# Delta rule's inverse: masked level copies on GpSimd, the second orientation by TensorE turns and ScalarE copies, and one key item moved ahead of a modulation sum

## The edit

The second product of each level and its subtraction are gone; after each level Tt is turned by TensorE and copied to Tn by ScalarE (step N, the form that TI had). GpSimd makes the masked copies of levels 1 to 6; its pooling sums move behind them. K15 moves ahead of A7, and POOL from before H5 to after H6.

```diff
-  ... TI VR L1 K7 KROW W0 K8 M1 VROW L2 K9 M2 TAILS L3 S K10 M3 A4
-  H0 K11 L4 M4 H1 A5 H2 L5 K12 M5 A6 H3 K13 H4 L6 K14 M6 POOL H5 UA A7 K15 H6 UB UC ...
+  ... TI VR L1 K7 KROW W0 K8 M1 VROW N1 L2 K9 M2 TAILS N2 L3 S K10 M3 N3 A4 H0 K11 L4 M4
+  N4 H1 A5 H2 L5 K12 M5 N5 A6 H3 K13 H4 L6 K14 M6 H5 UA K15 A7 H6 POOL UB UC ...
 # TensorE (ScalarE's part likewise: T{s}{n} copied to Tn)
-            def dn_first():
+            def dn_turn(s):
                 for n in range(TT):
-                    pe.wait_ge(sem("Tt"), n + 1)
-                    b = opened(f"T0{n}", 4 + n)
+                    pe.wait_ge(sem("Tt"), TT * s + n + 1)
+                    b = opened(f"T{s}{n}", 4 + n)
                     for h in range(GH):
                         last = pe.transpose(b[:, h * P:(h + 1) * P], Tt[:, n, h, :], ident[:, :])
 # TensorE, dn_outer
-                    if s < 6:
-                        b = opened(f"Pn{s}{n}", 4 + n)
-                        for h in range(GH):
-                            last = mm(b[:, h * P:(h + 1) * P], Tt[:, n, h, :], P1[:, n, h, :])
-                        closed(last, f"Pn{s}{n}")
 # VectorE, outer; level(1, n) at the end of dn_products is gone too
-                    if s < 6:
-                        inc(level(s + 1, n), "BT")
-                    freed(tt(Tt[:, n, :, :], ..., ALU.subtract)
-                          if s == 6 else after_turn(s, n, b), f"Pt{s}{n}")
+                    freed(tt(Tt[:, n, :, :], ..., ALU.subtract), f"Pt{s}{n}")
-                    if s < 6:
-                        bn = full(v, f"Pn{s}{n}")
-                        freed(tt(Tn[:, n, :, :], ..., ALU.subtract), f"Pn{s}{n}")
 # GpSimd
+            def level(s):
+                for n in range(TT):
+                    if s == 1:
+                        g.wait_ge(sem("Tt"), n + 1)
+                    else:
+                        full(g, f"P1{s - 1}{n}")
+                    g.tensor_tensor(BT[:, n, :, :], MT[:, n, :, :], lvl[:, s, :].unsqueeze(1).to_broadcast([P, GH, P]),
+                                    ALU.mult).then_inc(sem("BT"), 1)
+            level(1)
+            level(2)
             # stores of the key rows
+            spread_query(5)
+            level(3)
             # stores of the value rows
+            spread_query(6)
+            level(4)
+            spread_query(7)
+            level(5)
+            level(6)
+            for c in range(PCH):
+                pooling(c)
```

More of the change, by code:

```diff
@@ L75, in build @@
     stream = [("ada", i) for i in range(2 * D // IW)]
[L86 to L89, removed]
+    ORDER = ("W1 W2 QS W7 K0 CEXT W8 K1 QSUM W9 K2 QNORM W10 CONV BA AB W3 DSUM K3 W4 DNORM KSUM K4 GN W5 K5 GC KNORM "
+             "GBC KR ROWS KK W6 K6 TI VR L1 K7 KROW W0 K8 M1 VROW N1 L2 K9 M2 TAILS N2 L3 S K10 M3 N3 A4 H0 K11 L4 M4 "
+             "N4 H1 A5 H2 L5 K12 M5 N5 A6 H3 K13 H4 L6 K14 M6 H5 UA K15 A7 H6 POOL UB UC H7 UD A8 HE OWN A9 DMAX DEXP "
+             "V0 XA V1 XB V2 XC V3 XD V4 MX V5 V6 MW0 V7 VE MD MW1").split()
     ORDER = [(st.rstrip("0123456789"), int("0" + st.lstrip("ABCDEFGHIJKLMNOPQRSTUVWXYZ"))) for st in ORDER]
@@ L622, in dn_products @@
                         closed(last, f"kk{w}{h2}")
-            def dn_first():
+            def dn_turn(s):
                 for n in range(TT):
-                    pe.wait_ge(sem("Tt"), n + 1)
-                    b = opened(f"T0{n}", 4 + n)
+                    pe.wait_ge(sem("Tt"), TT * s + n + 1)
+                    b = opened(f"T{s}{n}", 4 + n)
                     for h in range(GH):
                         last = pe.transpose(b[:, h * P:(h + 1) * P], Tt[:, n, h, :], ident[:, :])
-                    closed(last, f"T0{n}")
+                    closed(last, f"T{s}{n}")
             def dn_inner(s):
@@ L818, in _ @@
                 "GN": lambda _: dn_heads(), "GC": lambda _: dn_cumulate(), "GBC": lambda _: dn_spread(),
-                "ROWS": lambda _: dn_rows(), "KK": lambda _: dn_products(), "TI": lambda _: dn_first(),
+                "ROWS": lambda _: dn_rows(), "KK": lambda _: dn_products(), "TI": dn_turn, "N": dn_turn,
                 "L": dn_inner, "M": dn_outer, "TAILS": lambda _: tails(), "POOL": lambda _: pool_maps(),
@@ L1116, in outer @@
                     b = full(v, f"Pt{s}{n}")
-                    if s < 6:
-                        inc(level(s + 1, n), "BT")
-                    freed(tt(Tt[:, n, :, :], Tt[:, n, :, :], b[:, :].rearrange("p (h i) -> p h i", h=GH), ALU.subtract)
-                          if s == 6 else after_turn(s, n, b), f"Pt{s}{n}")
+                    freed(tt(Tt[:, n, :, :], Tt[:, n, :, :], b[:, :].rearrange("p (h i) -> p h i", h=GH), ALU.subtract),
+                          f"Pt{s}{n}")
                     v.wait_ge(bank_free[6 + n], frees_at(f"Pt{s}{n}"))
                     v.sem_inc(sem("Tt"), 1)
-                    if s < 6:
-                        bn = full(v, f"Pn{s}{n}")
[L1125 to L1133, removed]
             def paged(ap):
@@ L1274, in dn_products @@
                     v.wait_ge(sem("Tt"), n + 1)
-                for n in range(TT):
-                    inc(level(1, n), "BT")
             def dn_values(_):
@@ L1701, in decay_matrices, with dn_turn @@
                 a.sem_inc(sem("ebc"), 1)
-            def dn_first(_):
+            def dn_turn(s):
                 for n in range(TT):
-                    b = full(a, f"T0{n}")
-                    freed(a.activation(Tn[:, n, :, :], b[:, :].rearrange("p (h i) -> p h i", h=GH), ACT.Copy), f"T0{n}")
-                    a.wait_ge(bank_free[4 + n], frees_at(f"T0{n}"))
+                    b = full(a, f"T{s}{n}")
+                    freed(a.activation(Tn[:, n, :, :], b[:, :].rearrange("p (h i) -> p h i", h=GH), ACT.Copy), f"T{s}{n}")
+                    a.wait_ge(bank_free[4 + n], frees_at(f"T{s}{n}"))
                     a.sem_inc(sem("Tn"), 1)
@@ L1776, in _ @@
                 "KROW": k_rows, "VROW": v_rows, "TAILS": tails, "CONV": conv_gates, "AB": decays,
-                "GC": chunk_decays, "GBC": decay_matrices, "TI": dn_first, "L": dn_inner, "UA": dn_values,
+                "GC": chunk_decays, "GBC": decay_matrices, "TI": dn_turn, "N": dn_turn, "L": dn_inner, "UA": dn_values,
                 "XC": out_squares, "XD": out_roots, "S": lambda _: att_exp(0), "H": att_head, "A": ada_rows,
@@ L1950, in add_back, with pooling @@
                 step(g.tensor_tensor(dst[:, d:T], src[:, d:T], src[:, 0:T - d], ALU.add))
-            for c in range(PCH):
+            def pooling(c):
                 src, at = proj[:, c, 0:T], 0
@@ L1965, in _ @@
                             step(g.tensor_tensor(pdT[r, c, 0:T], pdT[r, c, 0:T], proj[r, c, 0:T], ALU.subtract))
+            level(1)
+            level(2)
+            g.wait_ge(sem("k_rows"), 2)
+            for r in range(TT):
+                g.dma_start(k_prompt[0, 0, r * P:(r + 1) * P].rearrange("t h d -> t (h d)"), stg[:, r, :])\
+                 .then_inc(sem("krow_out"), 16)
+            spread_query(5)
+            level(3)
+            g.wait_ge(sem("v_rows"), 2)
+            for r in range(TT):
+                store(v_prompt[0, 0, r * P:(r + 1) * P].rearrange("t h d -> t (h d)"), vnat[:, r, :])
+            g.wait_ge(sem("k_rows8"), 1)
+            g.wait_ge(sem("v_rows8"), 1)
+            store(k_sample[0, :, 0].rearrange("q h d -> q (h d)"), nat8[:, 1, :])
+            store(v_sample[0, :, 0].rearrange("q h d -> q (h d)"), nat8[:, 2, :])
+            spread_query(6)
+            level(4)
+            g.wait_ge(sem("proj_out"), out_count(PCH - 1))
+            g.wait_ge(sem("rcnt_made"), 1)
+            g.wait_ge(sem("cT_made"), 1)
+            spread_query(7)
[3 more added lines that the diff above has]
+                pooling(c)
             g.sem_inc(sem("pool_prompt_done"), 1)
-            spread_query(6)
             g.wait_ge(sem("tails"), 3)
@@ L1971, in _ @@
                 g.dma_start(dst, src).then_inc(sem("tails_out"), 16)
-            spread_query(7)
             g.wait_ge(sem("max_diag"), 1)
```

## The computation

```python
decay = jnp.where(incl, jnp.exp(jnp.where(incl, diff, 0.0)), 0.0)
M = jnp.where(strict, jnp.einsum('bhnid,bhnjd->bhnij', kbeta, k) * decay, 0.0)
A = M + jnp.eye(C, dtype=M.dtype)
rhs = jnp.concatenate([v * beta[..., None], kbeta * jnp.exp(gcum)[..., None]], axis=-1)
sol = lax.linalg.triangular_solve(A, rhs, left_side=True, lower=True, unit_diagonal=True)
```

## Baseline

| | before |
|---|---|
| median of 3 runs | 587.96 us (581.58 to 591.18) |
| profiled execution / its span | 581.73 us / 580.0 us |
| TensorE busy | 526.3 us, 91% |
| VectorE busy | 349.9 us, 60% |
| ScalarE busy | 164.3 us, 28% |
| GpSimd busy | 53.9 us, 9% |
| chain that ended last | PE 64%, DVE 23%, DMA 5%, ACT 3%, issue 3% |
| key item on VectorE, product and reduction | 2274 ns and 2286 ns each, 16 of each |
| window 150 to 180 us | VectorE 28.66 busy of 30.00, DMA share 0.65 |
| window 200 to 240 us | VectorE 34.20 busy of 40.00, DMA share 0.63 and 0.81 |

### Its profile

The page is one execution under the profiler, slowest core; times in us unless marked ns, Lnnn a source line. Parts: engine busy times, 40 slices in busy tenths (PEclk is TensorE's granted clock), DMA queues, the critical chain, the costliest instruction groups (busy, mean ns, idle before and its releaser), DMA issues.

```text
span 580.0 us, 10245 instructions
## 1 busy us (share of the span) xinstructions
PE 526.3 (91%) x3943; PEld 441.2 (76%) x3943; DVE 349.9 (60%) x550; ACT 164.3 (28%) x233; POOL 53.9 (9%) x125
## 2 busy tenths in 40 slices
PE   6979999897897879898789589999999999999996
PEld 4557766674787767675554059889999999999996
DVE  2632579476998979944744537477646664645531
ACT  3301113611133222211000225256343434333430
POOL 6800000000106600000101000000000000000000
PEclk7889998997999999989989899999999999999999
DMA  9996585286088658533739998496655555455201
GB/s 292 320 324 203 162 254 191 73 216 201 20 264 265 186 182 289 182 111 118 246 124 386 382 353 284 153 291 214 217 188 176 173 191 174 154 191 162 84 8 33
DMA packets 98919, 116.53 MB, mean 201 GB/s; under 512 B 6301, under 2 KB 81262, under 8 KB 98854
## 3 DMA queue, kind: packets, MB, share of 16 engines
q1 hardware_dynamic: 93218, 104.42, 56.2%
q10 hardware_dynamic: 3908, 7.42, 3.5%
q0 software_dynamic: 1744, 4.04, 2.6%
HBM read 113.04 MB, written 2.99 MB: 200 GB/s over the span
## 4 chain that ended last, share of the span: by engine, by line
PE 64%; DVE 23%; DMA 5%; ACT 3%; issue 3%; ACTq 1%; DVEq 0%
PE bank L336 61%; DVE prod L942 5%; DVE s_all L1062 5%; DVE mats L942 3%; DMA ring<-in_ada_w_dram 2%; DMA ring<-in_w_out_dram 2%; DVE BTP L942 2%; DVE cv L1170 1%; DMA ring<-in_cache_v_dram 1%; PE bank L387 1%; PE bank L373 1%; PE bank L544 1%; DVE w_ab L942 0%; DVE cv L1172 0%; PE bank L909 0%
## 5 line engine op out<-in xcount | busy, mean ns | idle before, releaser
L336 PE MATMUL bank<-a_hi,w_part 128*128 128x264 f32 x832 | 152.1, 284 | 0.7 <-DVE a_lo L1507 0.7
L942 DVE TENSOR_TENSOR w_part<-ring,w_part 128x2048 fp32r<-128x2048 f32 (+1 forms) x38 | 84.8, 2236 | 83.0 <-ACT w_part L1751 83.0
L336 PEld LDWEIGHTS bank<-a_hi,w_part 128*128 128x128 f32 x832 | 128.7, 188 | 1.0 <-issue 0.9
L336 PE MATMUL bank<-a_lo,w_part 128*128 128x264 f32 x416 | 117.9, 283 | 0.0
L1751 ACT ACTIVATE w_part<-ring 128x2048 fp32r<-128x2048 f32 (+1 forms) x38 | 70.9, 1870 | 85.9 <-PE bank L336 75.1
L336 PE MATMUL bank<-hT,ring 128*128 128x264 f32 x352 | 83.2, 395 | 1.8 <-ACT proj L1598 1.8
L336 PEld LDWEIGHTS bank<-hT,ring 128*128 128x128 f32 x352 | 66.9, 193 | 15.7 <-issue 4.2
L336 PEld LDWEIGHTS bank<-a_lo,w_part 128*128 128x128 f32 x416 | 78.4, 189 | 0.1
L336 PE MATMUL bank<-hid_hi,w_part 128*128 128x264 f32 x352 | 64.9, 285 | 0.0
L336 PEld LDWEIGHTS bank<-hid_hi,w_part 128*128 128x128 f32 x352 | 54.5, 188 | 0.1
L336 PEld LDWEIGHTS bank<-ident 128*128 128x128 f32 x344 | 44.6, 209 | 9.6 <-issue 5.3
(11 more groups left out here) (333 smaller groups left out, 563.4 us busy)
## 6 DMA issues: line engine op xcount, KB each, us to landing
ring<-in_ada_w_dram SPq DMA_DIRECT2D x24, 1024.0 KB, 7.1
ring<-in_cache_k_dram SPq DMA_DIRECT2D x64, 256.0 KB, 3.6
ring<-in_w_in_dram SPq DMA_DIRECT2D x11, 1024.0 KB, 5.4
ring<-in_w_gate_dram SPq DMA_DIRECT2D x11, 1024.0 KB, 5.4
ring<-in_w_up_dram SPq DMA_DIRECT2D x11, 1024.0 KB, 5.5
ring<-in_cache_v_dram SPq DMA_DIRECT2D x40, 256.0 KB, 4.2
ring<-in_w_down_dram SPq DMA_DIRECT2D x8, 1024.0 KB, 5.2
ring<-in_cache_v_dram ACTq DMA_DIRECT2D x24, 256.0 KB, 5.0
```

The source lines that it names most:

```text
L336: return pe.matmul(out, lhsT, rhs, start=start, stop=stop, skip_group_check=True)
L942: return v.tensor_tensor(out, a, b_, op)
```

## On the chip

Slower: a run takes 0.77% more time than it did.

The changed kernel took 587.9 us (median of 12 runs, 585.58 to 593.03) against 583.68 us for the kernel before, run beside it (12 runs): ratio 1.0077, 95% interval 1.0052 to 1.0103. It is about 4 us slower, where 6 to 7 us less had been forecast.

A forecast was written before the change was run, and what follows sets the result against it. VectorE was taken to bound the kernel from 150 to 245 us. Of about 15.4 us taken from it some 4 survive, plus 2 to 3 us at the end: 6 to 7 us of 588, so 581 us, range 572 to 589.

The forecast's parts named there:

- The wait of about 4 us behind N3, and again behind N5: VectorE waits about 4 us behind each turn after levels 3 and 5, more than the 3.1 us each level saves.
- GpSimd's copies, hidden behind the key items: Masked copies moved to GpSimd, estimated at 1.3 to 1.5 us each, hidden behind VectorE's key items.
- Of 15.4 us some 4 surviving to K14: Up to the key item of level 6: of about 15.4 us taken from VectorE, some 4 us remain as gain.
- the 15.4 us taken from VectorE: Twelve masked copies (8.6 us) and ten of 22 subtractions (6.8 us) leave VectorE.
- the delays at A5 and the first scores: Level 4's turn delays the sum where VectorE already waits 3.42 us; about 2 us more lost at the first scores.
- K15 ahead of A7, for a further 2 to 3 us: The last key item fills VectorE's wait of 3.53 us before the last modulation sum; a further 2 to 3 us gained.
- The pooling's product, moved behind head 6: Pooling on TensorE, moved from before head 5: its delay costs head 6 about what head 5 gains.
- the slower side: GpSimd's copies slow VectorE's key items through shared memory, eating all the gain: 594 us; slower by over 2%, chance 0.04.

## Afterwards

### Why the prediction was wrong

**The main cause of the loss: the modulation sums stand behind the turns.** The new order puts the turns of the inverse behind levels 3 and 5 (N3 and N5) ahead of the modulation sums A4 and A6 on TensorE. A turn waits for VectorE's subtractions, and VectorE's next step is the sum's reduction, so the two engines wait for each other in turn. Before, A4's and A6's reductions followed without idle time; after, VectorE idled 5.19 and 5.38 us ahead of them. With the two sums put back ahead of the turns, and nothing else changed, the kernel took 581.7 us instead of 587.9, and 0.39% less than the kernel before (interval 0.02% to 0.76%) instead of 0.77% more. With fillers that kept the clock up and the order as changed, it took 585.8 us, still above the kernel before. The prediction had named this wait and its mechanism and counted about 8 us for it. It was on the wrong side because three terms of its sum failed: the size of these waits, and two that it put at nothing, the collisions of GpSimd's copies with VectorE and the fillers of head 6.

**The wait of about 4 us behind N3, and again behind N5.** It was 5.19 and 5.38 us, 2.6 us more in the two places together. The prediction took TensorE's durations from the kernel before, at full clock. But while it waited TensorE idled 4.83 us ahead of N3, and the granted clock averaged 0.83 from 190 to 200 us and 0.85 from 220 to 230 (1.00 before), so N3 took 1.97 us, A4's matmuls 2.52 and A6's 3.23, where at full clock they take 1.04, 1.93 and 1.93. With fillers that bridged most of the gaps, each of the two waits was 4.11 us in the one profiled run, at full clock: the prediction's about 4. What it left out was the clock. That kernel took 585.8 us, 2.1 less than the change alone, a difference that is not clear of noise. The Trainium skill, "TensorE: Matmul & The Clock Gate", section "What's actually happening", says that a gate passes part of the clock's pulses, by how busy the engine has been; the trace agrees that the clock fell where TensorE had idled.

**GpSimd's copies, hidden behind the key items.** The prediction estimated 1.3 to 1.5 us for a copy on GpSimd and counted no cost on VectorE. The copies' own time was a little under that: level 3's pair took 2.50 us, 1.25 each. That they cost VectorE nothing was wrong. The timelines of GpSimd and of VectorE in the kernel after:

```profile
157.96 3.38 POOL L1919 TENSOR_TENSOR BTP<-mats,lvl 128x512 f32<-128x512 f32 x1 [0.63 <-DVE mats L938]
163.43 4.54 POOL L1919 TENSOR_TENSOR BTP<-mats,lvl 128x512 f32<-128x512 f32 x2 [2.09 <-PE bank L336]
...
177.91 2.50 POOL L1919 TENSOR_TENSOR BTP<-mats,lvl 128x512 f32<-128x512 f32 x2 [7.90 <-PE bank L336]
```

```profile
156.24 1.64 DVE L938 TENSOR_TENSOR mats<-ident,BTP 128x512 f32<-128x512 f32 x1
157.91 2.29 DVE L938 TENSOR_TENSOR prod<-ring,qb 128x2048 f32<-128x2048 f32 x1
...
163.45 3.39 DVE L938 TENSOR_TENSOR prod<-ring,qb 128x2048 f32<-128x2048 f32 x1 [0.21 <-DVE nat L1042]
```

One engine stands while the other works: the copy that began at 157.96, just behind a key product, ended 1.14 us after it (161.34 against 160.20), and the product that began at 163.45, just behind a copy, took 3.39 us instead of 2.29. The subtraction at 156.24 ran beside another copy and took 1.64 us for 0.69. With one small operation at 208.85 (1.07 us for 0.29) and three beside the pooling, which now runs from 224 us (1.0 us together), these add up to about 3.9 us on VectorE. The Trainium skill, "SBUF — State Buffer", section "SBUF: two separate sides", says that VectorE, in an operation with two inputs in SBUF or in a two-port mode, and GpSimd take a shared pair of ports as an exclusive lock for a whole instruction. The trace agrees with these numbers. These collisions are not what made the change lose: with the sums put back ahead of the turns some 3.4 us of them remain and the kernel is no slower than before, and with the copies put back on VectorE, where they fall into its waits, the kernel took 588.8 us. But they are the largest term that the sum put at nothing; what they cost in time by themselves no run shows.

**Of 15.4 us some 4 surviving to K14.** The prediction set the 15.4 us taken from VectorE against the two waits and the delays at A5 and the first scores. The saving on VectorE was real. But by the end of level 6, right behind K14, the profiled kernel was 3.0 us behind (248.04 against 245.02). VectorE's waits for TensorE up to there had grown by 15.3 us: 5.19 and 5.38 before A4 and A6, 1.6 more before A5, 2.35 more before the first scores, 0.8 before level 4's subtractions. With the 3.9 us of collisions that makes 19.2 us against 15.4, a loss of 3.8, within a microsecond of what the profiles show. The delays at A5 and at the first scores were about as forecast.

**K15 ahead of A7, for a further 2 to 3 us.** From the end of level 6 to the copy of the state the profiled kernel took 21.07 us, before 20.17. K15, the last key item on VectorE, did fill the wait before A7's reduction (3.53 us became 0.85). But head 6 had 18 filler products on TensorE, matmuls without use that keep the engine busy, sized to run beside K15. With K15 ahead of them they held TensorE after the probabilities were ready, and VectorE waited 3.47 us. The prediction counted neither these fillers nor the clock, which was 0.66 from 250 to 260 us (0.96 before). The pooling's product, moved behind head 6, made VectorE wait 1.68 us there for 0.77 in its old place; that step was not tried by itself. With 2 fillers instead of 18 the changed kernel took 587.0 us, not clearly less; on the kernel with the sums ahead of the turns the same cut went from 581.7 to 578.7 us.

**The side of the outcome.** At the copy of the state, where the changed stretch ends, the profiled kernel stood 3.9 us behind the one before, where it should have been 6 to 7 us ahead. Of the 10 us or so between, the collisions put at nothing make up to 3.9, the wait behind head 6's fillers 3.5, and the two waits behind the turns 2.6. The prediction priced the slower side by collisions alone, at 594 us; they came, but ate about a quarter of the saving and not all of it. That 587.9 us lies inside the range given, 572 to 589, is luck: the range was counted from 588 us, the median of three runs of the kernel before, and twelve runs of it gave 583.7. What stays open is the share of single waits: the clock fell in different places in different runs, so one profile fixes each of them to a microsecond or so only.

### What to carry to other kernels

When work is taken from the engine that bounds a stretch, walk its next few instructions and ask which engine feeds each one and what stands ahead of that in its order: a step that waits for the first engine must not be queued ahead of one that the first engine waits for. Here swapping two such pairs was worth 6.2 us, more than the whole effect of the change. Fillers that keep a clock up are sized to the step they run beside; when that step moves, they must move or shrink, and that was worth about another 3 us.

### What the runs showed of the hardware

TensorE's granted clock fell after gaps that the kernel before didn't have, and this came on top of the gap: behind 4.83 us of idle time N3's transposes took 1.97 us instead of 1.04. The same gap did not always do it. With the sums ahead of the turns TensorE idled 1.53 us ahead of N3 in two profiled runs: in one the transposes took 1.97 us and the clock was 0.66 from 190 to 200 us, in the other they took 0.66 us for each chunk, and the clock was 1.00.

A copy on GpSimd and a two-input operation on VectorE, all of it in SBUF, did not overlap at all, in either order of arrival: 1.10 us were added to a product of 2.29 us, about as much as one copy takes. Two kinds of VectorE operation kept their pace beside the copies: subtractions that read PSUM (the pair at 207 us took 1.52 us as elsewhere, while GpSimd copied from 207.32 to 209.82) and reductions (2.29 us from 160.24, while a copy ran to 161.34).
